# A decoder trunk in eight steps a half: where the output block stands, and in which order VectorE takes residual, recurrence and convolution

### What does this kernel compute?

```python
z = x @ w_in + b_in
xr, gr, cb, cc, ch, gc, g_rnn, g_conv = jnp.split(z, SPLITS, axis=-1)
xr_c, c4_new = _causal_dwconv(c4_buf, xr, conv4_w)      # width 4
xr_c = xr_c + conv4_b
# _rglru: ga, gx = block-diagonal products of xr_c; r, i = sigmoid(ga), sigmoid(gx)
#   a = exp(-C * r * softplus(-lam)); b = sqrt(1 - a*a) * i * xr_c; h_t = a_t * h_(t-1) + b_t
hs, hT = _rglru(xr_c, h0, reset, w_rg_a, b_rg_a, w_rg_x, b_rg_x, rg_lambda)
y_rnn = (hs * jax.nn.silu(gr)) @ w_rnn_out
v, c3_new = _causal_dwconv(c3_buf, cc * ch, conv3_w)    # width 3
y_conv = (cb * v * jax.nn.silu(gc)) @ w_conv_out
m = jax.nn.sigmoid(g_rnn) * y_rnn + jax.nn.sigmoid(g_conv) * y_conv
out = m @ w_out
x = _layernorm(ALPHA * x + out, ln_g, ln_b)
```

### What was edited?

In every step but the first of a half, the output block's two tiles now stand ahead of xr and gr instead of behind them, and VectorE takes `residual` and `chain(h, c - 1)` ahead of the convolution instead of behind it. In step 0 the block stays behind xr and gr. In half 0, which has no output blocks, only VectorE's order changes. No operation is added or removed.

```diff
@@ half_order
     for c in range(NCH):
-        out += [("xr", c, t) for t in T] + [("gr", c, t) for t in T]
         i = block_at(h, c)
-        if i is not None:
-            out += [("o", i, 0), ("o", i, 1)]
+        block = [] if i is None else [("o", i, 0), ("o", i, 1)]
+        head = [("xr", c, t) for t in T] + [("gr", c, t) for t in T]
+
+        out += head + block if c == 0 else block + head
         out += [("cc", c, t) for t in T]
@@ prog_dve
                     CW = W if odd else XPAD - 3
+                    if c > 0:
+                        residual(h, block_at(h, c))
+                        chain(h, c - 1)
                     e.wait_ge(a_xr, s + 1)
                     e.wait_ge(ev["xr"], EV[(h, "xr", c, NT[odd] - 1)])
                     e.wait_ge(g_h4, s + 1)
...
                     ins.then_inc(d_cv, 1)
-                    if not odd:
-                        residual(h, block_at(h, c))
-                    if c > 0:
-                        chain(h, c - 1)
-                    if odd:
+                    if c == 0:
                         residual(h, block_at(h, c))
```

### What did one profiled run look like?

One profiled execution on the slowest core, in us unless ns is written; L12 is line 12 of the kernel. 1 busy time (PEld: TensorE's weight loads), 2 busy tenths in 40 slices (PEclk: granted clock), 3 DMA queues, 4 the chain that ended last, 5 costly groups with the idle time before them and its releaser, 6 DMA issues.

```text
span 2730.5 us, 41430 instructions; the slowest of 8 cores (2726.1 to 2730.5 us)
## 1 busy us (share of the span) xinstructions
PE 2664.8 (98%) x14208; PEld 1386.1 (51%) x14208; DVE 1685.4 (62%) x1575; ACT 1348.4 (49%) x1561; POOL 1010.3 (37%) x1239
## 2 busy tenths in 40 slices
PE   7999999999999999999999999999999999999997
PEld 2444455555444455556544445555654444555563
DVE  4773378833788248873388725886348862578525
ACT  4662276721667136762267514665136651566413
POOL 2220046510465306541055522553116651255303
PEclk9999999999999999999999999999999999999998
DMA  9846345682467945676246792656626679254552
GB/s 163 132 69 106 61 70 101 104 142 47 77 109 123 172 71 86 108 114 125 47 85 113 118 181 40 108 105 109 119 39 103 110 133 168 39 94 90 98 105 85
DMA packets 125625, 277.85 MB, mean 102 GB/s; under 512 B 61808, under 2 KB 61808, under 8 KB 124912
## 3 DMA queue, kind: packets, MB, share of 16 engines
q0 software_dynamic: 50112, 182.74, 44.9%
q1 hardware_dynamic: 75312, 92.47, 13.3%
HBM read 407.19 MB, written 37.32 MB: 163 GB/s over the span
## 4 chain that ended last, share of the span: by engine, by line
PE 81%; DVE 7%; ACT 5%; issue 5%; DMA 1%; POOL 1%; DVEq 0%; ACTq 0%; POOLq 0%
PE ps L324 73%; PE ps L350 7%; DVE xc L635 2%; PE ps L337 2%; DVE tx L607 1%; DMA xb_a<-xch 1%; ACT L508 1%; ACT av L508 1%; DVE ub L664 1%; DVE tx L600 1%; ACT ta L510 1%; ACT xr L439 1%; ACT xc L463 1%; DVE pb L622 1%; ACT sgc L496 0%
## 5 line engine op out<-in xcount | busy, mean ns | idle before, releaser
L324 PE MATMUL ps<-xb_b,wring 128*128 128x384 bf16 x6144 | 1019.1, 326 | 1.2 <-DVE ub L660 1.2
L324 PE MATMUL ps<-xb_a,wring 128*128 128x512 bf16 x4096 | 908.2, 380 | 34.8 <-DVE ub L671 16.2
L324 PEld LDWEIGHTS ps<-xb_b,wring 128*128 128x128 bf16 x6144 | 599.0, 98 | 404.0 <-issue 5.7
L324 PEld LDWEIGHTS ps<-xb_a,wring 128*128 128x128 bf16 x4096 | 399.1, 98 | 527.7 <-issue 55.5
L635 DVE SCALAR_TENSOR_TENSOR xc<-xr,parT,xc 128x1072 f32<-128x1072 bf16 (+1 forms) x192 | 264.3, 1376 | 250.6 <-ACT xc L465 118.8
L785 POOL DMA_DIRECT2D wring<-wall x319 | 183.2, 582 | 486.6 <-PE ps L324 442.9
L350 PE MATMUL ps<-wo,mb 128*128 128x512 bf16 x1088 | 246.3, 381 | 3.2 <-DVE mb L734 3.2
L823 POOL TENSOR_SCALAR stat<-stat 128x1 f32<-128x1 f32 x68 | 28.5, 419 | 591.9 <-ACT xo L415 591.9
L324 PE MATMUL ps<-pb,wring 128*128 128x384 bf16 (+1 forms) x1280 | 245.8, 347 | 0.7 <-issue 0.7
L324 PE MATMUL ps<-qb,wring 128*128 128x384 bf16 (+1 forms) x1280 | 245.8, 347 | 0.0
L500 ACT ACTIVATE ta<-ps,der 128x384 f32<-128x384 f32 (+1 forms) x160 | 100.1, 626 | 217.3 <-DVE pb L622 140.5
(11 more groups left out here) (129 smaller groups left out, 2989.7 us busy)
## 6 DMA issues: line engine op xcount, KB each, us to landing
wring<-wall POOLq DMA_DIRECT2D x319, 512.0 KB, 11.9
xres<-xblk SPq DMA_DIRECT2D x51, 512.0 KB, 3.9
xblk<-xres SPq DMA_DIRECT2D x47, 512.0 KB, 9.1
xblk<-xtok SPq DMA_DIRECT2D x17, 512.0 KB, 8.5
wo<-wout POOLq DMA_DIRECT2D x16, 512.0 KB, 23.4
y<-xblk SPq DMA_DIRECT2D x13, 512.0 KB, 3.9
gbt<-gb SPq DMA_DIRECT2D x4, 1024.0 KB, 39.7
xb_b<-xch POOLq DMA_DIRECT2D x3, 768.0 KB, 22.6
```

The lines of the kernel that those rows point to most:

```text
L324: ins = e.matmul(ps[:, n % 8, 0:N], wring[:, un % NSLOT, half, k, :], src[:, t, k, :] if src is xb[h % 2] else src[:, k, t * N:(t + 1) * N ...
```

### What were the times without the change?

| | before |
|---|---|
| median of the timed runs | 2732.22 us |
| the profiled execution's own time | 2732.26 us |
| its span (slowest core) | 2730.5 us |
| PE busy | 2664.8 us (98%) |
| DVE busy | 1685.4 us (62%) |
| ACT busy | 1348.4 us (49%) |
| POOL busy | 1010.3 us (37%) |
| chain that ended last | PE 81%, DVE 7%, ACT 5%, issue 5% |
| granted TensorE clock, by core | 0.997 to 0.998 |

### What was expected?

The prediction took TensorE to bound the kernel, busy for 2664.8 of 2730.5 us, so only small gaps could move. Its terms, -12 - 3 + 8 = -7 us, kept a little smaller, gave 2726 us, range 2716 to 2744.

### What happened to the run time?

Run time stayed within half a per cent, down by 0.22%.

The changed kernel takes 2725.6 us (median of 12 runs) against 2731.4 us before in the same comparison: a ratio of 0.9978, 95% interval 0.9969 to 0.9987. That is 5.9 us less. In four of the twelve runs after the change, and in two of the twelve before it, one die ran at a lower clock and the time was longer; they are left out of the ratio, and the other eight lie between 2724.7 and 2727.0 us.

What follows compares the result with a forecast made beforehand.

Steps and rivals of the forecast that it cites:

- half 0: Half 0, no block to fill the time: convolution's head start ahead of chain is lost, +1.2 us in seven steps, +8 us.
- even halves: Halves 2, 4, 6: the wait for ch's eviction goes, 0.5 to 0.6 us a step won, -12 us over 21 steps.
- ring: Half 0: square root 12.3 us after the gates, chain 6.3, convolution 4.3 and cast 1.5, about 24.5 us.
- Odd halves: Odd halves: 0 in steps with a block, perhaps 3 us won in step 7.
- step 7: Odd halves' step without a block: waits 5.3 us for the cast in four steps, perhaps 3 us of it goes.
- the steps with a block: Odd halves: TensorE has no gap and the cast still comes about 1 us before the gates, so 0.
- The way to the other side: Halves 2 to 6: residual through cast take 1.5 us more than counted, gates wait 1 us a step, 2756 us.

### Why was the prediction right, and where its terms were off?

The forecast was 2726 us, from -12 us in the even halves with output blocks, -3 in the odd ones and +8 in half 0. The kernel took 2725.6 us. That it came out within 1 us is luck. The directions were right, but the even halves brought 5.1 us instead of 12, the odd ones 8.6 instead of 3, half 0 cost 11.9 instead of 8, and 3.9 us came from passages that the forecast did not count; these errors cancelled.

**Main cause of the outcome.** The recurrence ahead of the convolution is what wins: with that part alone the kernel took 2717.1 us against 2730.6 before. VectorE then fills the time in which it had waited for xc, and evicts ch as soon as it is projected; TensorE's wait for that eviction, 16.2 us in 28 steps, is gone. What makes the net only 5.9 us is, first, half 0, where the same order lengthens the ring that sets the pace: its seven steps grew from 161.1 to 173.0 us, and with the old order in half 0 alone the kernel took 2714 to 2715 us, 10 to 11 us less than the changed one. Second, the earlier place of the output block and of its residual: with both left where they were, the kernel took the 2717.1 us, about 8 us less than the changed one.

**Half 0: right direction, too small.** The step was that a ring of square root, recurrence, convolution and cast of 24.5 us replaces a step of 23.3 us, +1.2 us in seven steps, +8 us. The ring measured 24.2 us, and the step that it replaced took 23.05 us in five of the seven cases; both had been counted 0.3 us too long, so the difference of 1.2 us held. What the forecast left out was the clock. On the slowest core two of the seven steps took 25.91 us, as the granted clock fell from 1.00 to a mean of 0.67 in the stretch behind the 2.5 us wait: 16 matmuls of 512 columns took 5.30 us instead of 3.62, 3.4 us in the two steps together. With ten matmuls put into the wait, no core had such a stretch, and the growth was 8.6 us. Measured: +11.9 us on the slowest core, 10.3 us on the cores with one such step. That TensorE has two clocks, 1.2 and 2.4 GHz, is in the Trainium skill, "TensorE: Matmul & The Clock Gate", section "Part 1: The HAM clock gate". The trace agrees: the full level's 0.216 us from one matmul to the next becomes 0.427 us for about half of the 16, which makes the 1.68 us more, and the 0.67 is a mean of the two levels.

**Even halves: right that the wait goes, wrong that the cast has time to spare.** The step was that the gates can start after 24.5 to 24.7 us and so TensorE's own 25.1 us set the pace, -12 us. The wait for ch did go (12.3 us of its 16.2 lay in these halves, the rest in half 0), but the cast ended after 25.15 us and the gates waited for it; the steps take 25.4 us on average. Two terms were short. The recurrence began after 13.2 us, not 12.6: VectorE's queue was late, and the block's residual, which stood ahead of the recurrence, ended only after 13.3. Statistics and cast took 2.3 us behind the convolution, not 2.0. With the block and its residual left behind they took 1.5: the block's earlier place puts xr and with it the statistics 2.5 us later (start after 19.0 us against 16.5), and they end 1.1 us behind the convolution. Measured: -5.1 us. With block and residual left in place the steps took TensorE's own 25.03 or 25.04 us, -13.4 us, so the size that was forecast is there to be had, but not in this form.

**Odd halves: step 7 right, the other steps missed.** For step 7 the forecast was that 3 of 5.3 us of waiting for the cast would go; 3.3 us went. For the steps with a block it said that TensorE has no gap, and so 0. That was wrong: the steps took 27.8 or, more often, about 28.1 us, as the gates' banks were freed only by the block's residual, which ended 0.12 us before the gates' weight load started. Now all take 27.83, -5.3 us over 24 steps. They also did so in the kernel with the recurrence alone moved, in which the residual frees the same banks but ends 3 us earlier. The row of the timeline had no wait in brackets, though most of these steps were 0.25 us longer than TensorE's own work, and I took the first step that I read for all.

**Merge and the step around it: not forecast.** From step 7 over the merge to the next step 0 the seven passages are 3.9 us shorter. The waits for ch's eviction in step 7 lay there, by the trace of the kernel before 2.4 us in the four even halves and 0.9 us in halves 3 and 5, and they are gone; what makes the last 0.6 us was not isolated.

**The way to the other side** was that residual, recurrence, convolution, statistics and cast would take 1.5 us more than counted and the gates wait 1 us in each step. They took about 0.5 to 0.6 us more, and a step became 0.4 us longer than TensorE's own work. How near this way lay shows in a kernel with the block first but the recurrence behind the convolution: 2806.1 us, with 79.3 us of waiting for the cast. Its convolution starts 1.9 us later in the even steps and some 3 to 3.7 us later in the odd ones, which alone uses up the 2.5 us by which the cast had been early there. In the even halves GpSimd's last statistic also ran beside VectorE's scan and took 2.17 us instead of 0.19; in the odd ones it had done so before (2.14 us). Some 7 us of the loss on the slowest core are four even steps of 29.2 us instead of 27.5, with TensorE's clock lowered behind waits of 2.3 us.

### What carries over to other kernels?

When work is moved into an idle stretch of an engine, go through the stages one by one and write down the ring that then closes: the recurrence ahead of the convolution won 13.4 us where output blocks filled TensorE's time, and lost 10.3 us in the half that had none. A change of two parts may owe its gain to one alone: here the recurrence's place made it, and the block's and residual's place cost about 8 us of it. The kernel with the recurrence alone moved, and with the old order in half 0, was not run; as an estimate from the two runs it takes 2707 us (2717.1 less the 10 us that half 0 gave back). Measure steps by the distance between equal instructions over a whole stretch, since the 0.25 us a step that the odd halves lost stood in no row of the list of waits.

### What did the runs show of the hardware?

- TensorE's granted clock fell to a mean of 0.67 over the stretch behind a wait of 2.48 us, behind one or two of seven like waits on each core: about half of 16 matmuls ran at the 1.2 GHz level, 0.427 us apart. Behind waits of 2.3 to 2.5 us it did so two to four times on each core in the even halves of the kernel with the recurrence behind the convolution and the block first. It never did so in half 0 of the kernel before, with waits of 0.9 us at most, nor with 0.34 us left of the filled wait.
- A GpSimd instruction on 128 x 1 values took 2.13 to 2.17 us in most steps beside VectorE's scan of 2.3 or 2.6 us and ended with it. Beside the last part of the convolution it took 0.9 to 1.4 us, beside the block's residual, which reads one operand from PSUM, 0.19 us, and as much with VectorE idle. In this kernel that decides when the cast behind it starts.
